# A hybrid decoder layer on eight cores: response tables moved ahead of the first tile, transfers of w_up spread, one MLP tile split

### Which function is being tuned?

```python
def hybrid_layer(x, c, r0, s0_re, s0_im, pos0, ...):
    mod = einsum('bd,de->be', silu(c), w_ada) + b_ada
    sh1, sc1, gt1, sh2, sc2, gt2 = split(mod, 6)
    h = rms_norm(x, norm1_g) * (1 + sc1) + sh1
    q, k, v, g, u, gate_r, gate_s = split(h @ w_in, IN_SPLITS)       # 1024 -> 4608
    q, k = rotary(q, pos), rotary(k, pos) * RET_DK ** -0.5
    ret, r_new = retention(q, k, v, r0)                              # 4 heads, chunks of 128
    ret = rms_normalize(ret) * silu(g)
    ssm, s_re, s_im = s5(u, s0_re, s0_im, lam_re, lam_im, log_dt, b_re, b_im, c_re, c_im, d_skip)
    ssm = gelu(ssm)
    ssm = ssm * sigmoid(ssm @ w_glu)
    merged = sigmoid(gate_r) * (ret @ w_br) + sigmoid(gate_s) * (ssm @ w_bs)
    x = x + gt1 * (merged @ w_out)
    h2 = rms_norm(x, norm2_g) * (1 + sc2) + sh2
    return x + gt2 * (square(relu(h2 @ w_up)) @ w_down), r_new, s_re, s_im
```

### What does the change do?

1. The zero fill of `Toep` covers only what is stored. The output weights `Cl` are made before tile 0, and the responses `K` (made on TensorE, evicted by VectorE and ScalarE) before and in iteration 0, not in iterations 3 to 6. The buffer `Kb` lies elsewhere. The state weights are made in iterations 0 and 1, by parts, written in the order of memory. The loads of `Toep` are issued in iteration 3 (before: 7) and it is reordered in iterations 5 and 6 (before: 8). GpSimd makes rotation tables 8 and 16 before iteration 0 and 32 in it. The first modulation blocks are loaded behind the store of the responses.
2. The S5 rotation reads the copy of the state input, not the PSUM bank, and the banks are free once the copy is made.
3. The gating of the first S5 unit stands behind the norm of the next tile; the last unit's outputs are loaded into another buffer, one iteration earlier.
4. Block 1 of w_up is requested in iteration 25, and blocks 2 to 6 one in each of iterations 25 to 29, block 7 in iteration 31 (before: 1 to 7 all in iteration 25).
5. In the MLP, tile 2's up projection is cut in halves; the first stands between the first and second half of the down projections of tiles 0 and 1. The state updates of the sampled sequences 0 to 3 stand in iterations 3 and 4.

```diff
 def qk_1(T):          # and gate_r, gate_s
-        e.wait_ge(s_a, 2 * s_begun(T - 1) + 1 + j)
 def vg_1(T):
-        if 4 <= T <= 7:
-            e.wait_ge(t_Kd, 2 * (T - 4) + 1 + j)
-            e.wait_ge(t_Ka, 2 * (T - 4) + 1 + j)
+        if T == 0:
+            e.wait_ge(t_Kd, 7 + j)
+            e.wait_ge(t_Ka, 7 + j)
 # TensorE
 front_1(0)
 mod_A()
+for i in range(4):
+    tables_K(i)
 for T in range(NT):
...
     qk_1(T)
+    if T == 0:
+        for i in range(4, 8):
+            tables_K(i)
...
-    if T in (1, 2):
-        tables_wst(T - 1)
-    if 3 <= T <= 6:
-        tables_K(2 * T - 6)
-        tables_K(2 * T - 5)
+    if T in (2, 3):
+        tables_wst(T - 2)
...
-down_F01()
-up_F(2)
+down_F01((0, 1))
+up_F(2, 0, 4)
+down_F01((2, 3))
+up_F(2, 4, 8)
 # ScalarE
-if T == 8:
+if T in (5, 6):
     e.wait_ge(d_toep, 128)
-    for i in range(4):
+    for i in (0, 1) if T == 5 else (2, 3):
...
 # VectorE
+def state_weights(hf, part):
+    g = slice(8 * hf, 8 * hf + 8)
+    p = [PW[:, c, 0:8, g].rearrange("p l g -> p g l").unsqueeze(2).to_broadcast([128, 8, 16, 8]) for c in range(2)]
+    w = [EB[:, c, g, :].unsqueeze(3).to_broadcast([128, 8, 16, 8]) for c in range(2)]
+    t = [x.rearrange("p (g m l) -> p g m l", g=8, m=16) for x in tL]
+    tt_(t[0], w[0], p[part], MUL)
+    tt_(t[1], w[1], p[1 - part], MUL)
+    tt_(Wall[:, part, g, :].rearrange("p g x -> p (g x)"), tL[0], tL[1], (SUB, ADD)[part])
+def K_dve(i):
+    kq = K_ORDER[i]                     # (0, 1, 4, 5, 2, 3, 6, 7)
+    if i == 0:
+        e.wait_ge(d_s5p, 32)
+    e.wait_ge(t_K, i + 1)
+    ...
 def rot_S5(s):
-    e.tensor_tensor(out=H[:, part, :], in0=bank(b + part), in1=glv(cosT, hf), op=MUL)
+    e.tensor_tensor(out=H[:, part, :], in0=Dsb[:, part, :], in1=glv(cosT, hf), op=MUL)
 input_factor()
-e.wait_ge(d_kd, 16)
-state_weights(0)
 front_ms(1)
 mod_A()
 front_xn(1)
-state_weights(1)
+out_weights_re(0)
+out_weights_im(0)
+out_weights_re(1)
+K_dve(0)
+K_dve(1)
+out_weights_im(1)
+K_dve(2)
+K_dve(3)
 for T in range(NT):
     rot_1(T)
     if T == 0:
-        out_weights_re(0)
-        out_weights_im(0)
+        e.wait_ge(d_kd, 16)
+        state_weights(0, 0)
+        K_dve(4)
+        K_dve(5)
+        state_weights(0, 1)
+        K_dve(6)
+        K_dve(7)
+        state_weights(1, 0)
 # GpSimd
 def load_adaB(j):
...
     else:
         e.wait_ge(m_mmA, 4)
+        e.wait_ge(d_kd, 32)
...
-        for k in range(1, 8):
-            load_wup(k)
+        load_wup(1)
+    if 25 <= it <= 29:
+        load_wup(it - 23)
+    if it == 31:
+        e.wait_ge(p_ssmg, 17)
+        load_wup(7)
 # SyncE, ahead of load_rot(1) and load_mask(0)
+e.wait_ge(t_Kd, 8)
+e.wait_ge(t_Ka, 8)
+e.dma_start(out=kdd[:, :, 0:128], in_=Kb[0:16]).then_inc(d_kd, 16)
```

More of the change, by code:

```diff
@@ L246, in build_program @@
         uTd = AR.alloc([4, 128], BF16)
+        ssmU = [ssm, ssm, ssm, None]
         ygd = uTd.rearrange("p a b -> p (a b)")
@@ L249, in build_program @@
         uT = AR.alloc([4, 512], BF16)
+        ssmU[3] = uT
         krd = AR.alloc([4, 128], BF16)
@@ L312, in build_program @@
         Cni = AR.alloc([16, 16], F32)
-        AR.at(R_S5 + 8 * KB)
+        AR.at(R_G)
         Kb = AR.alloc([32, 128], BF16)
@@ L497, in build_program @@
         f_dn = sem("f_dn")
+        f_dh = sem("f_dh")
         f_ga = sem("f_ga")
@@ L506, in build_program @@
         d_Rn = [sem("d_Rn%d" % i) for i in range(2)]
-        N_LDT, N_ANG, N_PW, N_WALL, N_CL = 2, 12, 34, 77, 89
+        N_LDT, N_ANG, N_PW, N_CL0, N_CL, N_WALL = 2, 12, 34, 71, 77, 89
+        K_ORDER = (0, 1, 4, 5, 2, 3, 6, 7)
         N_POOL = 4 + 5 * 11 + 2
@@ L536, in build_program, with up_block, seqs_of @@
         IT_GLUD = 22
+        def up_block(T, pos):
+            return (pos + 4) % 8 if T == 2 else pos
+        def seqs_of(T):
+            return {3: (0, 1), 4: (2, 3)}.get(T, (T - 1,) if T >= 5 else ())
         def n_glu(u, m):
@@ L576, in qk_1 @@
                         e.wait_ge(r_rt, 2 * (T - 1) + 1 + j)
-                    if T in (2, 3):
-                        e.wait_ge(t_wstc, 2 * (T - 2) + 1 + j)
+                    if T in (3, 4):
+                        e.wait_ge(t_wstc, 2 * (T - 3) + 1 + j)
                     if s_begun(T - 1) is not None:
                         e.wait_ge(s_Dc, 2 * s_begun(T - 1) + 1 + j)
-                        e.wait_ge(s_a, 2 * s_begun(T - 1) + 1 + j)
                     if T == PD + 3 and j == 0:
@@ L719, in tables_wst @@
                 for gq in range(2):
-                    e.wait_ge(r_rt, 2 * (part + 2) - 1 + gq)
+                    e.wait_ge(r_rt, 2 * (part + 3) - 1 + gq)
                     for gi in range(8):
@@ L723, in tables_wst, with tables_K @@
                     ins.then_inc(t_wst, 1)
[L725 to L731, removed]
-                else:
-                    e.wait_ge(r_gs, T + 1)
+            def tables_K(i):
+                kq = K_ORDER[i]
+                b = 2 + i % 2
+                e.wait_ge(t_dve, N_CL0 if i < 4 else N_CL)
+                if i < 2:
+                    e.wait_ge(m_evA, 2)
+                else:
+                    e.wait_ge(t_Kd, i - 1)
+                    e.wait_ge(t_Ka, i - 1)
                 for gi in range(4):
@@ L806, in glu @@
                 for c in range(4):
-                    ins = e.matmul(bank(b), lhsT=wglu[:, CB[c], CB[m] * 128:(CB[m] + 1) * 128], rhs=ssm[:, c, :], start=c == 0, stop=c == 3)
+                    ins = e.matmul(bank(b), lhsT=wglu[:, CB[c], CB[m] * 128:(CB[m] + 1) * 128], rhs=ssmU[u][:, c, :], start=c == 0, stop=c == 3)
                 ins.then_inc(p_glu, 1)
@@ L864, in gate_r @@
                             e.wait_ge(s_Dc, 2 * s_begun(16) + 1 + hh)
-                            e.wait_ge(s_a, 2 * s_begun(16) + 1 + hh)
                     for mi in range(4):
@@ L883, in gate_s @@
                         e.wait_ge(s_Dc, 2 * s_begun(16 + T) + 1 + hh)
-                        e.wait_ge(s_a, 2 * s_begun(16 + T) + 1 + hh)
                     for mi in range(4):
@@ L998, in pe_program, with up_F @@
             front_2(15, 0)
-            def up_F(T):
+            def up_F(T, lo=0, hi=8):
                 e.wait_ge(d_h2[T % 2], 16 * (T // 2 + 1))
-                for f4 in range(8):
-                    i = 8 * T + f4
+                for pos in range(lo, hi):
+                    f4 = up_block(T, pos)
+                    i = 8 * T + pos
                     if i >= 4:
@@ L1027, in down_F, with down_F01 @@
                 ins.then_inc(f_dn, 1)
-            def down_F01():
+            def down_F01(chunks):
                 e.wait_ge(p_ba, NT)
@@ L1033, in down_F01 @@
                 e.wait_ge(f_hid, 16)
-                for c in range(4):
+                for c in chunks:
                     e.wait_ge(d_wdn[c], 32 if c < 3 else 48)
@@ L1042, in down_F01 @@
                             ins.then_inc(f_dn, 1)
+                        if c == 1 and T == 0:
+                            ins.then_inc(f_dh, 1)
             def state_dec(b_):
@@ L1062, in pe_program @@
                     up_F(T + 1)
-                if T == 2:
-                    state_dec(0)
-                state_dec(T - 1)
+                for b_ in seqs_of(T):
+                    state_dec(b_)
                 down_F(T)
@@ L1204, in store_yg, with K_act @@
                 e.dma_start(out=dst[hf], in_=yg.rearrange("p h (g n) -> p (h g) n", g=8)).then_inc(d_yw, 16)
+            def K_act(i):
+                kq = K_ORDER[i]
+                e.wait_ge(t_Kd, i + 1)
+                src = bank(2 + i % 2)[0:16, :].rearrange("p (g c) -> p g c", g=4)
+                e.copy(out=Kb[0:16, kq * 4:(kq + 1) * 4, 0:112], in_=src[:, :, 0:112]).then_inc(t_Ka, 1)
             front_sq(0)
@@ L1210, in act_program @@
             store_hT(0)
+            for i in range(4):
+                K_act(i)
             for T in range(NT):
@@ L1233, in act_program @@
                     e.copy(out=oTs, in_=bank(7)).then_inc(r_oTs, 1)
-                if T in (1, 2):
+                if T in (2, 3):
                     for gq in range(2):
-                        i = 2 * (T - 1) + gq
+                        i = 2 * (T - 2) + gq
                         e.wait_ge(t_wst, i + 1)
[L1238 to L1243, removed]
+                        e.copy(out=Wst[:, T - 2, gq * 8:(gq + 1) * 8, :].rearrange("p g q -> p (g q)"), in_=bankbf(gq)).then_inc(t_wstc, 1)
                 if T == 4:
@@ L1356, in dve_program @@
         def dve_program(e):
-            e.memset(Toep[0:16], 0.0).then_inc(t_tz, 1)
+            e.memset(Toep[0:16].rearrange("p g c -> p (g c)")[:, 0:32 * 112], 0.0).then_inc(t_tz, 1)
             e.memset(nhalf, -0.5).then_inc(c_ident, 1)
@@ L1454, in prods @@
                 return p, w, t
[L1456 to L1464, removed]
+            def state_weights(hf, part):
[7 more added lines that the diff above has]
+            def K_dve(i):
+                kq = K_ORDER[i]
+                if i == 0:
```

(93 more changed lines are left out.)

### What did one profiled run look like?

The page is one execution under the profiler, slowest core; times in us unless marked ns, Lnnn a source line. Parts: engine busy times, 40 slices in busy tenths (PEclk is TensorE's granted clock), DMA queues, the critical chain, the costliest instruction groups (busy, mean ns, idle before and its releaser), DMA issues.

```text
span 1257.1 us, 31737 instructions; the slowest of 8 cores (1238.9 to 1257.1 us)
## 1 busy us (share of the span) xinstructions
PE 1062.6 (85%) x12388; PEld 777.7 (62%) x12388; DVE 529.7 (42%) x1028; ACT 399.3 (32%) x878; POOL 232.5 (18%) x249
## 2 busy tenths in 40 slices
PE   0168899858788699999789998699999999999995
PEld 0134566445555577777568886387777777777762
DVE  4876535628377345654334331132232322222232
ACT  1125464555453133444134442021112222111110
POOL 1237413314234123232111130000000000000000
PEclk9978788769788789999899999899999999999998
DMA  9966769939834844433992369622111221221101
GB/s 182 171 149 147 143 127 172 221 83 188 183 93 97 153 107 122 132 102 104 195 212 104 117 142 214 130 80 89 60 60 60 75 87 60 69 68 60 59 27 42
DMA packets 115778, 147.26 MB, mean 117 GB/s; under 512 B 52888, under 2 KB 71832, under 8 KB 115632
## 3 DMA queue, kind: packets, MB, share of 16 engines
q0 software_dynamic: 26608, 45.62, 23.9%
q1 hardware_dynamic: 67616, 90.84, 23.5%
q10 hardware_dynamic: 21408, 8.78, 2.6%
HBM read 152.29 MB, written 38.54 MB: 152 GB/s over the span
## 4 chain that ended last, share of the span: by engine, by line
PE 63%; DMA 11%; DVE 10%; issue 6%; POOL 4%; ACT 2%; SPq 1%; another core or an unknown queue 1%; ACTq 1%; DVEq 1%; POOLq 0%
PE PS L1016 19%; PE PS L1026 17%; PE PS L910 4%; DMA kdd<-arena 4%; PE PS L888 4%; DVE arena L1371 3%; DMA ysd<-arena 3%; PE PS L1040 2%; DMA arena<-ysd 2%; PE PS L585 2%; POOL arena L1922 2%; PE PS L605 2%; PE PS L869 2%; SPq L2171 1%; PE PS L955 1%
## 5 line engine op out<-in xcount | busy, mean ns | idle before, releaser
L1016 PEld LDWEIGHTS PS<-arena 128*128 128x128 bf16 x4352 | 244.2, 98 | 3.3
L1016 PE MATMUL PS<-arena 128*128 128x128 bf16 x4352 | 245.6, 219 | 0.0
L1026 PE MATMUL PS<-arena 128*128 128x512 bf16 x960 | 211.7, 381 | 0.0
L1026 PEld LDWEIGHTS PS<-arena 128*128 128x128 bf16 x960 | 93.9, 98 | 111.2 <-issue 2.7
L1876 DVE TENSOR_TENSOR arena<-PS,arena 128x1024 f32<-128x1024 f32 x17 | 20.8, 1224 | 227.0 <-PE PS L1026 186.8
L1343 ACT ACTIVATE arena<-arena 128x1024 bf16<-128x1024 f32 x17 | 18.0, 1057 | 299.0 <-DVE arena L1879 299.0
L1335 ACT ACTIVATE arena<-PS 128x512 bf16<-128x512 f32 x136 | 77.8, 593 | 110.3 <-PE PS L1016 69.9
L1093 ACT ACTIVATE arena<-PS,arena 128x128 bf16<-128x128 bf16 x256 | 92.6, 472 | 48.4 <-DVE arena L1491 24.6
L2095 POOL TENSOR_TENSOR arena<-arena 128x1 f32<-128x1 f32 x17 | 9.3, 550 | 496.7 <-DVE arena L1883 496.7
L1850 DVE TENSOR_TENSOR arena<-arena 128x512 bf16<-128x512 bf16 x136 | 56.4, 424 | 97.8 <-ACT arena L1335 97.0
L585 PE MATMUL PS<-arena 128*128 128x512 bf16 x272 | 76.6, 445 | 13.8 <-DVE arena L1610 10.1
(11 more groups left out here) (191 smaller groups left out, 1483.4 us busy)
## 6 DMA issues: line engine op xcount, KB each, us to landing
arena<-xin SPq DMA_DIRECT2D x34, 512.0 KB, 5.2
arena<-k_rot SPq DMA_DIRECT2D x17, 512.0 KB, 4.7
x1d<-arena SPq DMA_DIRECT2D x17, 512.0 KB, 3.5
arena<-x1d SPq DMA_DIRECT2D x17, 512.0 KB, 4.7
yout<-arena SPq DMA_DIRECT2D x17, 512.0 KB, 3.0
arena<-w_in POOLq DMA_DIRECT2D x4, 2048.0 KB, 27.6
arena<-w_ada POOLq DMA_DIRECT2D x8, 1024.0 KB, 13.6
arena<-w_up POOLq DMA_DIRECT2D x8, 1024.0 KB, 34.7
```

The costliest lines, as they stand in the source:

```text
L1016: ins = e.matmul(bank(2 + i % 4)[:, fi * 128:(fi + 1) * 128], lhsT=wup[k][:, f * 128:(f + 1) * 128], rhs=hT2[T % 2][:, k, :], start=k == 0 ...
L1026: ins = e.matmul(bank(6 + hf), lhsT=hid2[T % 2][:, f, :], rhs=wdn(f)[:, hf * 512:(hf + 1) * 512], start=i == 0, stop=i == 31)
```

### How fast was the old version?

| | |
|---|---|
| time, median of 3 (range) | 1253.44 us (1251.56 to 1256.33) |
| the profiled execution: time, span | 1258.68 us, 1257.1 us |
| TensorE / VectorE / ScalarE / GpSimd busy | 85% / 42% / 32% / 18% |
| mean DMA rate | 117 GB/s |
| zeros to `kdd` (112 KB), issue to landing | 35.7 us |
| responses to `kdd` (128 KB), issue to landing | 14.0 us |
| `dskip` (32 KB) and `seqp` (8 KB), issue to landing | 7.6 us and 29.6 us |
| first pass / second pass / MLP begin, about | 60 us / 441 us / 738 us |

### Did it help?

The edit saved 0.89% of the run time.

The changed kernel takes 1241.6 us (median of 6 runs, 1237.42 to 1247.11) against 1254.29 us of the kernel before (median of 6). The ratio is 0.9911, 95% interval 0.9889 to 0.9934: faster by 0.9%, some 11 us, where 37 us were forecast. It lies 3.6 us outside the range given.

What follows compares the result with a forecast made beforehand. Up to 841 us it saw three stages with different limits, then the MLP bound by TensorE alone at 28.3 us a tile. Terms: 1253 - 18 (first pass) - 10 (second) - 7 (MLP) = 1218 us; predicted 1216, between 1196 and 1238.

Steps and rivals of the forecast that it cites:

- 6 us off: Start of first pass: first addition of the responses waits for both small tables, first modulation block for the store; costs 6 us.
- TensorE waits for weights: Start of first pass: the responses are made in this wait, saving 4.6 us in each of iterations 3 to 6, together 18 us.
- forecast to win 18 us: First pass: what is left of the gains after taking off 8 us for transfers and 6 us for the start.
- The way to end slower: Responses' store lands late (35.7 us), modulation weights come late, w_up blocks delay reloads: about 1262 us; slower by over 0.5%: 0.05.
- 26 us for the responses and the table's way through DRAM: First pass: 18 us of response matmuls in iterations 3 to 6, plus 8.1 us of TensorE's wait in iterations 6 to 8.
- 6 us for the S5 rotation from the copy: First pass: rotating from the copy and gating behind the norm remove a 10.1 us wait of first matmuls; 6 counted.
- 8 us off for transfers that are already full: Late first pass: transfers already fill 0.93 of the engines' time at 200 GB/s, so 8 us are taken off.
- 10 us for w_up's blocks spread out: Second pass: spreading seven w_up blocks removes most of 15 us idle, but each iteration carries 2 MB more: 10 us.
- half a tile of w_up, 7.1 us, now fits into: MLP: TensorE waited 13.7 us for w_down; half a tile of w_up fills part of it: 7 us gained.
- the two failed steps: Start of first pass: 6 us off for small tables and store; MLP: 7 us gained by half a w_up tile.

### Why was the forecast wrong?

**Main cause.** The change gains, but less than a third of what was forecast, because it delays the first tile by 21.6 us (first projection at 83.1 us instead of 61.5). The S5 responses were put ahead of it, and their first addition waits for two small tables (dskip and seqp) that are asked for at 44 us, while the projection weights (10 MB as read in float32, 5 MB as stored) are under way, and have both landed only at 72 to 79 us. With the two tables asked for first and nothing else changed, the first projection began 13.3 us earlier, the second pass 12.5 us earlier, and the kernel took 1232.65 us, a ratio of 0.9818 (0.9782 to 0.9855) against 0.9911 (0.9889 to 0.9934).

**The failed step: "6 us off" for the start.** The forecast saw this wait and that one table takes 29.6 us to land, and put it down, together with the later modulation block, as 6 us. The first tile began 21.6 us later. Of that 13.3 us went when the tables were asked for first, and 8.3 us remained: the responses' own matmuls and the output weights `Cl` that they are made from, which the forecast had called free since "TensorE waits for weights" then. The arithmetic was there to be done: tables asked for at 44 us, 30 us to land, then half of the responses, twice the 4.6 us that a quarter took before, is 83 us, against a first projection at 61 us. The first pass was forecast to win 18 us and won 3.2. The way to end slower that the forecast feared did not come: the store of the responses landed after 4.2 us, not after 35.7 as the store of zeros had.

**What the first pass wins behind its start: the size came out, the terms were not measured.** The forecast had 26 us for the responses and the table's way through DRAM, 6 us for the S5 rotation from the copy, and 8 us off for transfers that are already full: 24 us. From first projection to second pass it took 337.2 us before and 312.4 us after (310.5 to 314.5 us in the six kernels of the experiments), 24.8 us less. No run took one of the terms alone, so that their sum fits may be luck. A new wait stands where an old one was: 15.1 us for the last w_ada block in tile 9 (counted from 0), at a transfer share of 0.99, in place of the 8.1 us (13.9 us on core 3) in which TensorE stood behind ScalarE's reordering of the table.

**The second pass: size about right, reason half.** Forecast were 10 us for w_up's blocks spread out; 12.5 us were measured in the two profiled executions (5.8 to 13.6 us over the six executions with the same second pass, 9.2 us in their median), 12.1 us of them between tiles 10 and 12. With blocks 1 to 6 together again that stretch took 40.1 us instead of 34.8 (46.9 before), so the spreading gives about 5 us. The other 7 us are put down to the load of the last S5 outputs, which took 20.3 us amid the seven blocks and 4.0 us ahead of them; the traces suggest it, and no run tried it by itself. That the size came out is luck in part: the forecast had no term for this load.

**The MLP: wrong, 7 us forecast, 0.9 measured.** That "half a tile of w_up, 7.1 us, now fits into" the wait for w_down holds only if that half tile has its input. Its h2 was asked for by SyncE behind the last store of h2 (15.3 us) and nine gain rows, and took 12.9 us to land, so TensorE waited 12.5 us for h2 instead of 13.7 us for w_down. With the first reload of h2 asked for ahead of that store, the second ahead of the first output's store, and nothing else changed, the stretch took 512.1 us instead of 518.1 and the kernel had a ratio of 0.9861 (0.9844 to 0.9878). The forecast had read which wait the new work fills, not what the new work itself waits for.

**The sum.** The forecast's terms add up to 1218 us, and it named 1216. With the tables asked for first and h2 reloaded earlier, the kernel has a ratio of 0.9734 (0.9666 to 0.9803), which is 1221 us on the 1254 us of the kernel before, while the middle one of the three runs behind that ratio took 1227 us. Of the 25.6 us by which the forecast missed, the two failed steps so cover 15 to 21 us. What is left is of the size of the 8.3 us of work that still stands ahead of the first projection; that was not tried by itself.

### What carries over to other kernels?

Work that is moved into idle time brings its own inputs along: find when each was asked for and what it stands behind in the queues, and add that to its time before calling the slot free. A small transfer asked for behind megabytes can land as late as they do, as here, so ask for small inputs first. Take a delay at the start of a pipelined pass to pass through to the end unless something later is proven to wait for a fixed moment. Here 12.5 of the 13.3 us won at the start reached the second pass, and the kernel ended 8 us (one profiled execution) to 12 us (timed runs) earlier; the two candidates for a fixed moment, the last modulation block of the first pass and w_down, are asked for behind the work itself and moved along with it.

### What did the runs show of the hardware?

A transfer of 8 KB took 29.7 us from issue to landing while 10 MB of weights were under way from the other queue. The three blocks of these weights landed at 53.6, 73.9 and 80.3 us and the small table at 74.3 us, and on each of the eight cores it landed within 1.3 us of the second block. Not every queue was held so: a store of 256 KB that ScalarE asked for at 46.2 us landed in 11.0 us. What in SyncE's queue holds the small table was not tried. Asked for at the start of the kernel, the same 8 KB took 15.2 us, by which time the 32 KB asked for just before had landed too.

When two transfers count on one semaphore, the landing that a trace gives for the first can be the other's increments: the same 32 KB transfer showed 8.0 us on a shared semaphore and 27.9 us on its own. Neither had been expected; the run that waited for the 32 KB table alone was built on the 8.0 us and moved the start by 1.1 us only.
